# Two attention stages rebuilt: P turned by a matmul with diag(1/denominator), two value products per block, two copies of P's parts

## The chip, the cores and the metric

The kernel runs on one core of a Trainium2 chip. The metric is device time in microseconds (us) of one launch, lower is better. Engines are named as in the profile: PE multiplies matrices (PEld is its weight load), DVE and ACT are the vector and the activation engine, POOL is the third elementwise engine, SP issues DMA transfers. PE writes to PSUM, which has 8 banks of 512 f32 columns.

## The reference

Two transformer blocks in f32 on one sequence of 1024 tokens, width 1024. What matters here are their attentions.

```python
# first block: 6 query heads of 64, 2 key heads, keys within 128 tokens, a bias by distance, a sink per head
m = max(max(scores), sink); p = exp(scores - m)
p = p / (sum(p) + exp(sink - m));  out = p @ v
# second block, mixer A: 8 query heads, 2 key heads, the 128 tokens up to the query, bias table, sink
# mixer B: 8 heads, causal over all 1024 tokens; three dilated windows merged by
num = sum(w * o);  den = sum(w * s);  out = num / den
```

Around them stand a state space mixer, a Fourier mixer, projections and two or three feed-forward layers per block. Mixer B is computed as one causal softmax, with the count of windows that hold a key in its bias table.

## The kernel before, in words

**Arithmetic.** Each f32 matrix that needs its full precision is held as a high part in the type float32r and a low part, the rest; three products of parts (high high, high low, low high) stand for one product. A few matmuls take plain f32 tiles instead, for example, outside the attention, line 2011 (in `states`: 6 turns, 2 halves, 8 blocks) and line 2026.

**Stages.** Semaphores order five instruction streams, one per engine, each written out in program order. Attention "bi" (`att_bi`, first block) has 6 heads, "ab" (`att_ab`, second block) has 8 heads with a sink (mixer A) and 8 causal ones (mixer B). A *unit* is one head and one block of 128 queries: 48 units in bi with two or three key blocks, 128 in ab, 64 of them with one or two, and 64 with one to eight. Four units are a *group*; a head has two. Units are numbered by m, groups by g = m // 4.

**One unit.** PE computes the scores (`scores`, line 2331, two products, keys in two parts) two units ahead, into one of two score areas. DVE (`score`, line 2468) adds the bias and takes the row minimum of the negated scores into P's buffer `pr` (three of them). ACT (`exps`, line 2399) takes the exponential in place and its sum. PE (`turn_p`, line 2344) transposes each 128x128 block of P into PSUM bank 4 or 5, at most four blocks (a *chunk*) to a bank. ACT (`high`, line 2412) copies a chunk into `ph`, DVE (`low_`, line 2478) writes the rest into `pl`. There is one `ph` and one `pl` for a group: `high` of a group's first unit waits for `at_pv`, the value products of the group before.

**One group.** PE (`values`, line 2361) multiplies V's high and low parts with `ph` and V's high part with `pl` into bank 6, right after the last turn of the group and the turn of the next group's first unit. A V tile holds two heads side by side, so half of the 128 rows that come out are used. DVE (`denom`, lines 2486 and 2488) adds the sinks (`sinks` on ACT, line 2420) and takes reciprocals, PE (`spread`, line 2370) turns them into bank 7 by four transposes, ACT (`spread_out`, line 2425) copies them to `rr`, and DVE (`scale`, line 2497) multiplies. For every odd head ACT (`y_high`, line 2430) and POOL (`att_pool`, line 2529) split the result into the parts that the output projection reads.

**Around it.** `out_pe` (products in `rows_chunk_pe`, line 900) starts the output projection when `at_nrm` says that all groups are scaled. SP loads Q, K, bias and V for the heads (`att_load_q`, `att_load_k`, `att_load_v`), in order, and after the last split (`at_yl`) the projection's third weight chunk and later ones; POOL splits those (lines 286 and 290). In bi's first units ACT, DVE and POOL also finish the state space mixer's gate (`gated_act`, `gated_dve`, `gated_low_pool`).

Of the kernel before, what the change touches and what calls it, by code (L numbers as in the profile page):

```python
# [20 lines left out]
P = 128  # L21
# [92 lines left out]
def build(nc, t, out, last=6):  # L114

    ctx = ExitStack()
    with ctx:
# [805 lines left out]
        def out_pe(e, p):  # L923

            heads_out = 6 if p == 0 else 22
            e.wait_ge(S("at_nrm"), 12 if p == 0 else 44)
            if p == 0:
                e.wait_ge(S("gl_l"), 6)
                e.wait_ge(S("gl_h"), 6)
            for grp in range(2):  # L930
                for m in range(4):
                    g = NG_G[p][grp] + m
                    if m in (0, 3):
                        landed = heads_out - 2 if m == 0 else heads_out - 1 + grp
                        e.wait_ge(S("at_yl"), landed)
                        e.wait_ge(S("at_yh"), landed)
# [1205 lines left out]
        class Head:  # L2142
            def __init__(self, q_row, k_row, k_ver, v_col, v_ver, row, slot, half, tab, off, width, keys, sink):
                self.q_row, self.k_row, self.k_ver, self.v_col, self.v_ver = q_row, k_row, k_ver, v_col, v_ver
                self.row, self.slot, self.half, self.tab, self.off, self.width = row, slot, half, tab, off, width
                self.keys, self.sink = keys, sink

        class Att:


            def __init__(self, name, z, heads, h0, ch0, width):
                self.name, self.z, self.heads, self.h0, self.ch0 = name, z, heads, h0, ch0
                self.n = len(heads) * TT
                self.q0, self.k0, self.v0 = (144, 64, (32, 0)) if z else (0, 0, (0, 0))
# [17 lines left out]
            def last_unit(self, key, ver):  # L2172
# [5 lines left out]
        att_bi = Att("bi", 0, [Head(h * HD, 384 + h // 3 * HD, h // 3, 0, 0, h // 3 * HD, 5 + h // 2, h % 2, h, P, 3 * P, near2, h)  # L2178
                               for h in range(6)], 0, 0, 384)
        att_ab = Att("ab", 1, [Head(h * HD, 512 + h // 4 * HD, h // 4, 0, 0, h // 4 * HD, h // 2, h % 2, h, P, 2 * P, near1, 6 + h)  # L2180
                               for h in range(8)] +
                     [Head(640 + h * HD, 1152 + h * HD, 2 + h, P + h // 2 * P, 1 + h // 2, h % 2 * HD, 4 + h // 2, h % 2, 8 + h,
                           896, SEQ, causal, None) for h in range(8)], 6, len(att_bi.chunks), 1024)

        class AttMem:
            def __init__(self, s, ph, pl, kbs, q2, kh, kl, tab, v, pr):
                w = 1024 if s.qs == 1024 else 384
                scr = R2 + ((G_OUT2 if s.z else G_OUT1)[0] + 2) % NBUF * 16 * KB
                self.ph = at(f"ph_{s.name}", [P, kbs, 512], F32R, ph)
                self.pl = at(f"pl_{s.name}", [P, kbs, 512], F32R, pl)  # L2190
# [3 lines left out]
                self.v = [[at(f"{n}_{s.name}{i}", [P, TT, P], F32R, o + k * 4 * KB) for k, n in enumerate(("vvh", "vvl"))]  # L2194
                          for i, o in enumerate(v)]
                self.pr = [at(f"pr_{s.name}{i}", [P, w], F32, o) for i, o in enumerate((*pr, scr))]
                self.rr = [at(f"rr_{s.name}{i}", [P, 512], F32, scr + 4 * KB + i * 2 * KB) for i in range(2)]
                self.t = [at(f"t_{s.name}{i}", [P, 2, 512], F32, scr + 8 * KB + i * 4 * KB) for i in range(2)]

        k_ = lambda *v: [int(x * KB) for x in v]  # L2200
        mem_bi = AttMem(att_bi, 44 * KB, 0, 5, k_(24, 28), k_(32, 18), k_(36, 40), k_(67.5, 69), k_(10), k_(64, 65.5))
        mem_ab = AttMem(att_ab, 0, 16 * KB, 8, k_(32, 36), k_(40, 44), k_(48, 52), k_(56, 60), k_(64, 72), k_(80, 84))
        sk = at("sk", [P, 14], F32, R3 + 7328)
        ast = at("ast", [P, 4, 8], F32, R3 + 7392)
        NM, DEN, ES, RD = range(4)
# [67 lines left out]
        def att_load_v(e, s, a, h):  # L2273

            d = s.heads[h]
            if h and s.heads[h - 1].v_ver == d.v_ver:
                return
            if d.v_ver >= 2:
                e.wait_ge(S("at_pv"), s.h0 * 2 + s.last_unit("v", d.v_ver - 2) // 4)
            for i in range(2):  # L2280
                e.dma_start(a.v[d.v_ver % 2][i][:].bitcast(F32), vd[i][:, :, d.v_col:d.v_col + P]).then_inc(S(f"at_v{d.v_ver % 2}"), 16)

        def att_sp(e, s, a):
            for par in range(2):
                e.wait_ge(S(f"z_st{par}"), z_stores(s.z, par))
            if s.z == 0:
# [5 lines left out]
                att_load_v(e, s, a, 0)  # L2292
                e.wait_ge(S("gl_l"), 6)
# [4 lines left out]
                for h in range(2, len(s.heads)):  # L2298
                    att_load_k(e, s, a, h)
                    att_load_q(e, s, a, h)  # L2300
                return
# [5 lines left out]
        def att_first_sp(e, s, a):  # L2307
# [10 lines left out]
            att_load_v(e, s, a, 0)  # L2318

# [15 lines left out]
        def att_pe(e, s, a):  # L2335
            n, g_ = s.h0 * TT, s.h0 * 2

            def turn_p(m):
                d, b, k0, k1, chunks = s.units[m]
                e.wait_ge(S("at_exp"), n + m + 1)  # L2340
                for q, c0, c1 in chunks:
                    wait(e, S("at_lo"), s.ch0 + q - 1)
                    for k in range(c0, c1):
                        mm = e.transpose(PS[:, 4 + q % 2, (k - c0) * P:(k - c0 + 1) * P],  # L2344
                                         a.pr[m % 3][:, (k - k0) * P:(k - k0 + 1) * P], ident[:])
                    mm.then_inc(S("at_tr"), 1)

            def values(g):
                us, kb0, kb1 = s.group(g)
                d = us[0][0]  # L2350
                e.wait_ge(S("at_lo"), s.unit_end(4 * g + 3))
                e.wait_ge(S(f"at_v{d.v_ver % 2}"), s.v0[d.v_ver % 2] + 32 * (d.v_ver // 2 + 1))
                wait(e, S("at_nrm"), g_ + g)
                if s is att_bi and g == 0:
                    e.wait_ge(S("gl_s"), 3)
                vh, vl = a.v[d.v_ver % 2]
                todo = [(v, x, k) for v, x in ((vh, a.ph), (vh, a.pl), (vl, a.ph)) for k in range(kb0, kb1)]
                for i, (v, x, k) in enumerate(todo):
                    bs = [u[1] % 4 for u in us if u[2] <= k < u[3]]
                    c = slice(bs[0] * P, bs[-1] * P + P)  # L2360
                    mm = e.matmul(PS[:, 6, c], v[:, k, :], x[:, k - kb0, c], start=i == 0, stop=i == len(todo) - 1,  # L2361
                                  skip_group_check=True)
                mm.then_inc(S("at_pv"), 1)

            def spread(g):
                e.wait_ge(S("at_rd"), g_ + g + 1)
                wait(e, S("at_rc"), g_ + g)
                for k in range(4):
                    r = 4 * (g % 2) + k
                    mm = e.transpose(PS[:, 7, k * P:(k + 1) * P], ast[:, RD, r:r + 1].to_broadcast([P, P]), ident[:])  # L2370
                mm.then_inc(S("at_r"), 1)

            if s is att_ab:
                z_all_freed(e, 1)
                scores(e, s, a, 0)
                scores(e, s, a, 1)
            else:
                e.wait_ge(S("gl_s"), 2)
            for m in range(s.n):
                if m + 2 < s.n and (m % 4 or m == 0):  # L2380
                    scores(e, s, a, m + 2)
                if m % 4 or m == 0:
                    turn_p(m)
                else:
                    spread(m // 4 - 1)
                if m % 4 == 3:
                    if m + 3 < s.n:
                        scores(e, s, a, m + 3)
                        turn_p(m + 1)
                    values(m // 4)  # L2390
                if s is att_bi and 12 <= m < 12 + len(PIECES):
                    tab_pe(e, m - 12)
            spread(s.n // 4 - 1)

        def exps(e, s, a, m):
            _, _, k0, k1, _ = s.units[m]
            x, r, n = a.pr[m % 3][:, 0:(k1 - k0) * P], m % 8, s.h0 * TT
            e.wait_ge(S("at_s"), n + m + 1)
            e.activation(x, x, ACT.Exp, scale=-1.0, bias=ast[:, NM, r:r + 1], accum_out=ast[:, DEN, r:r + 1])\  # L2399
             .then_inc(S("at_exp"), 1)  # L2400

        def att_act(e, s, a):
            n, g_, p_ = s.h0 * TT, s.h0 * 2, s.h0

            def high(m):
                _, b, _, _, chunks = s.units[m]
                _, kb0, _ = s.group(m // 4)
                if m % 4 == 0:
                    wait(e, S("at_pv"), g_ + m // 4)
# [379 lines left out]
```

## Time and profile before

| | us |
|---|---|
| median of 3 runs (lowest, highest) | 3510.54 (3509.14, 3513.67) |
| profiled execution | 3517.96 |
| its span | 3516.2 |
| PE busy | 3244.8 (92%) |
| PEld busy | 2633.6 (75%) |
| DVE busy | 1805.5 (51%) |
| POOL busy | 1656.6 (47%) |
| ACT busy | 1213.0 (34%) |

The span runs from the first instruction to the last. Busy times are sums over a program of many stages, and matmuls overlap one another, so PE's number is no measure of how full PE is. What follows from a stage is read in that stage.

### The profile page before, as it was taken

Reading aid. Unit: us, or ns where it says so; the run is one execution under the profiler, and the core shown is the slowest. Engines: PE = TensorE matmul, PEld = TensorE weight load, DVE = VectorE, ACT = ScalarE, POOL = GpSimd, SP = SyncE. Lnnn points to the kernel's source line nnn. Section 1 sums busy time; section 2 is a strip of 40 time slices with the busy share of each in tenths; the row PEclk is TensorE's granted clock in tenths of the full one; section 3 lists DMA queues with packets and bytes.
Section 4 is the critical chain, followed back from the end, with each engine's and each line's share of the span. In section 5 each row is a group of like instructions: output and inputs, shape, how many; then the busy total and the mean of one; then the engine's idle time right before and its main releaser. Section 6 shows DMA issues by size and latency. Waiting matters only on the chain.

```text
span 3516.2 us, 40420 instructions
## 1 busy us (share of the span) xinstructions
PE 3244.8 (92%) x15143; PEld 2633.6 (75%) x15143; DVE 1805.5 (51%) x2429; ACT 1213.0 (34%) x2329; POOL 1656.6 (47%) x1159
## 2 busy tenths in 40 slices
PE   6978889899999999999999999888898999999987
PEld 3865568677777787788887888866677788887875
DVE  6879662878885225655522131365526655532133
ACT  3135362444442113333412130265513334312132
POOL 3321116655557667644476642210056644476652
PEclk8989899999999999999999999998899999999998
DMA  5524414322324432223245234444242223245232
GB/s 189 117 99 137 122 49 174 126 90 72 123 75 147 185 122 78 85 78 126 72 161 209 96 124 138 150 109 120 60 165 67 86 78 126 72 161 211 104 125 86
DMA packets 286911, 414.58 MB, mean 118 GB/s; under 512 B 26536, under 2 KB 211051, under 8 KB 285589
## 3 DMA queue, kind: packets, MB, share of 16 engines
q1 hardware_dynamic: 218968, 240.41, 22.8%
q10 hardware_dynamic: 62812, 154.67, 11.6%
q0 software_dynamic: 4960, 17.22, 1.5%
q8 instruction: 108, 1.77, 0.2%
q14 instruction: 63, 0.51, 0.1%
HBM read 324.79 MB, written 93.75 MB: 119 GB/s over the span
## 4 chain that ended last, share of the span: by engine, by line
PE 71%; DVE 15%; ACT 7%; issue 4%; DMA 2%; ACTq 1%; POOL 1%; SPq 0%; DVEq 0%; POOLq 0%
PE PS L900 63%; PE PS L2361 4%; DVE pl_ab L2478 1%; DVE cset L1340 1%; DVE ss L1216 1%; DVE cset L1338 1%; DMA w_raw<-ffn_w_down 1%; DVE pt L769 1%; PE PS L836 1%; ACT ph_ab L2412 1%; PE PS L2344 1%; DVE h_lo L894 1%; ACT pr_ab L2399 1%; ACT act L743 1%; DVE cset L1452 1%
## 5 line engine op out<-in xcount | busy, mean ns | idle before, releaser
L1244 POOL TENSOR_TENSOR sl<-ss,sh 128x512 fp32r<-128x512 f32 x300 | 436.4, 1460 | 478.6 <-ACT sh L1231 477.4
L290 POOL TENSOR_TENSOR w_lo<-w_raw,w_hi 128x512 fp32r<-128x512 f32 x460 | 641.0, 1425 | 16.0
L286 POOL CAST w_hi<-w_raw 128x2048 fp32r<-128x2048 f32 x115 | 226.9, 1973 | 658.1 <-DMA w_raw<-w_in 200.3
L1452 DVE TENSOR_TENSOR cset<-cset,PS 128x512 f32<-128x512 f32 x360 | 236.3, 684 | 403.2 <-PE PS L900 355.7
L900 PE MATMUL PS<-h_hi,sh 128*128 128x512 f32 x960 | 378.8, 395 | 27.2 <-ACT cset L1390 25.3
L900 PE MATMUL PS<-h_lo,sh 128*128 128x512 f32 x960 | 376.3, 392 | 0.0
L900 PE MATMUL PS<-h_hi,sl 128*128 128x512 f32 x960 | 376.2, 392 | 0.0
L971 DVE TENSOR_TENSOR a_lo<-aT,a_hi 128x1024 fp32r<-128x1024 f32 x66 | 104.2, 1582 | 487.6 <-ACT a_hi L968 487.6
L900 PE MATMUL PS<-w_hi,a_hi 128*128 128x512 f32 x1056 | 329.3, 393 | 19.6 <-POOL w_lo L290 14.8
L1231 ACT ACTIVATE sh<-ss 128x512 fp32r<-128x512 f32 x285 | 180.1, 632 | 478.5 <-DVE ss L1216 478.2
L900 PE MATMUL PS<-w_lo,a_hi 128*128 128x512 f32 x1056 | 328.1, 392 | 0.0
L900 PE MATMUL PS<-w_hi,a_lo 128*128 128x512 f32 x1056 | 327.6, 391 | 0.0
L1216 DVE TENSOR_TENSOR ss<-sr 128x512 f32<-128x512 f32 x300 | 315.1, 1051 | 1.0 <-PE PS L900 1.0
L900 PE MATMUL PS<-x_hi,sh 128*128 128x512 f32 x720 | 280.5, 390 | 3.9 <-POOL sl L1244 2.3
L900 PE MATMUL PS<-x_hi,sl 128*128 128x512 f32 x720 | 280.1, 389 | 0.0
L900 PE MATMUL PS<-x_lo,sh 128*128 128x512 f32 x720 | 280.1, 389 | 0.0
L968 ACT ACTIVATE a_hi<-aT 128x1024 fp32r<-128x1024 f32 (+1 forms) x66 | 69.8, 1061 | 523.7 <-PE PS L900 510.9
L900 PEld LDWEIGHTS PS<-w_hi,a_hi 128*128 128x128 f32 x1056 | 200.0, 190 | 63.1 <-POOL w_lo L290 16.1
L900 PEld LDWEIGHTS PS<-h_hi,sh 128*128 128x128 f32 x960 | 181.8, 189 | 73.2 <-POOL sl L1244 21.5
L900 PEld LDWEIGHTS PS<-w_lo,a_hi 128*128 128x128 f32 x1056 | 200.2, 190 | 42.0
L900 PEld LDWEIGHTS PS<-w_hi,a_lo 128*128 128x128 f32 x1056 | 200.1, 189 | 42.1
L900 PE MATMUL PS<-h_hi,w_hi 128*128 128x512 f32 x562 | 211.7, 411 | 12.4 <-DVE h_lo L894 11.9
(362 smaller groups left out, 6348.6 us busy)
## 6 DMA issues: line engine op xcount, KB each, us to landing
w_raw<-ffn_w_down SPq DMA_DIRECT2D x88, 512.0 KB, 4.2
sr<-ffn_w_gu SPq DMA_DIRECT2D x80, 512.0 KB, 5.1
ad<-cset ACTq DMA_DIRECT2D x66, 512.0 KB, 3.1
w_raw<-w_down SPq DMA_DIRECT2D x44, 512.0 KB, 4.3
xs<-px ACTq DMA_DIRECT2D x40, 512.0 KB, 2.6
sr<-w_up SPq DMA_DIRECT2D x40, 512.0 KB, 5.1
aT<-ad ACTq DMA_DIRECT2D x3, 5632.0 KB, 17.2
w_raw<-w_out SPq DMA_DIRECT2D x32, 512.0 KB, 4.4
```

The costliest lines, as they stand in the source:

```text
L286: e.tensor_copy(w_hi[b][:, 0:n], w_raw[b][:, 0:n]).then_inc(S("w_hi"), 1)
L290: op = e.tensor_tensor(w_lo[b][:, s], w_raw[b][:, s], w_hi[b][:, s].bitcast(F32), ALU.subtract)
L743: e.activation(act1[:], src, ACT.Square, accum_out=stat[:, 0, T:T + 1]).then_inc(S("n_sq"), 1)
L769: e.scalar_tensor_tensor(b.tmp[:], src, stat[:, 2, T:T + 1], b.g[:], ALU.mult, ALU.mult)\
L900: mm = e.matmul(o, a[ai], b[bi], start=start and first, stop=stop and end, skip_group_check=shared)
L968: e.activation(a_hi[b][:], src, ACT.Copy).then_inc(S("a_hi"), 1)
L971: e.tensor_tensor(a_lo[b][:], src, a_hi[b][:].bitcast(F32), ALU.subtract).then_inc(S("a_split"), 1)
L1216: e.tensor_tensor(s.sum[p][:], s.part(c, k0, n0), s.part(c, k1, n1), op).then_inc(S("s_sum"), 1)
L1231: e.activation(s.hi[p][:], src, ACT.Copy).then_inc(S("s_hi"), 1)
L1244: e.tensor_tensor(s.lo[p][:], src, s.hi[p][:].bitcast(F32), ALU.subtract).then_inc(S("s_op"), 1)
L1452: e.tensor_tensor(out, out, PS[:, b, :], op).then_inc(S("s_ev"), 1)
L2361: mm = e.matmul(PS[:, 6, c], v[:, k, :], x[:, k - kb0, c], start=i == 0, stop=i == len(todo) - 1, skip_group_check=True)
```

## The change

P is turned by a plain matmul of `pr` (weights) with `dg`, a diagonal of 1/denominator that POOL makes for each unit from the identity; so P comes out turned and divided. The sink's term joins the exponential as one more column of `pr`. A V tile now holds one head's high part in one half of the columns and its low part in the other, which half holds which depending on the head; one product with `ph` and one with `pl` give four terms in the two halves of bank 6, and ACT (`y_part`) and DVE (`y_sum`) add the halves. `ph` and `pl` have two copies, P's buffers are four, turned chunks go round three banks (4, 5, 7), scores are issued three units ahead, and a group's value products come after the second turn of the next group. The loops on the five engines change with that, and `out_pe` waits per bank.

```diff
 def out_pe(e, p):
-            e.wait_ge(S("at_nrm"), 12 if p == 0 else 44)
+                        e.wait_ge(S("at_yl"), done - 2 if m == 0 and grp == 0 else done - 1 + grp)
                     rows_chunk_pe(e, g, g % NBUF, from_tiles(2 * m, grp),
-                                  ("n_tmp", p * 8) if grp else None,
+                                  ("n_tmp", p * 8) if grp else ("at_ad", [2 * done - 1, 2 * done - 1, 2 * done - 1, 2 * done]),
...
 def att_load_v(e, s, a, h):
+                r = (d.half + i) % 2 * HD
+                e.dma_start(a.v[d.v_ver % 2][:, :, r:r + HD].bitcast(F32), vd[i][:, :, d.v_col:d.v_col + HD])\
+                 .then_inc(S(f"at_v{d.v_ver % 2}"), 16)
...
 def turn_p(m):
-                e.wait_ge(S("at_exp"), n + m + 1)
+                e.wait_ge(S("at_dg"), n + m + 1)
                 for q, c0, c1 in chunks:
-                    wait(e, S("at_lo"), s.ch0 + q - 1)
+                    if q >= 3:
+                        e.wait_ge(S("at_lo"), s.ch0 + q - 2)
...
-                        mm = e.transpose(PS[:, 4 + q % 2, (k - c0) * P:(k - c0 + 1) * P],
-                                         a.pr[m % 3][:, (k - k0) * P:(k - k0 + 1) * P], ident[:])
+                        mm = e.matmul(PS[:, TURN_BANK[q % 3], (k - c0) * P:(k - c0 + 1) * P],
+                                      a.pr[m % 4][:, (k - k0) * P:(k - k0 + 1) * P], a.dg[m % 2][:], start=True, stop=True)
...
 def values(g, part, parts):
+                    wait(e, S("at_ad"), g_ + g)
-                todo = [(v, x, k) for v, x in ((vh, a.ph), (vh, a.pl), (vl, a.ph)) for k in range(kb0, kb1)]
+                todo = [(x, k) for k in range(kb0, kb1) for x in (a.ph[g % 2], a.pl[g % 2])]
...
 def att_pe(e, s, a):
...
             for m in range(s.n):
+                if m + 3 < s.n:
+                    scores(e, s, a, m + 3)
+                turn_p(m)
+                if m > 4 and m % 4 == 1:
+                    values(m // 4 - 1, 0, 1)
...
 def att_act(e, s, a):
...
+            def y_part(g):
+                e.wait_ge(S("at_pv"), g_ + g + 1)
+                wait(e, S("at_yl"), s.h0 + (g // 4 - 1) * 2 + g % 2 + 1 if g >= 4 else 0)
+                r, o = (slice(h * HD, (h + 1) * HD) for h in (d.half, 1 - d.half))
+                e.activation(a.t[g % 2][r], PS[o, 6, :], ACT.Copy).then_inc(S("at_yp"), 1)
...
+                if m + 2 < s.n:
+                    exps(e, s, a, m + 2)
                 high(m)
+                if m % 4 == 0 and m >= 8:
+                    y_part(g - 2)
...
 def att_dve(e, s, a):
...
+            def share(m):
+                e.wait_ge(S("at_exp"), n + m + 1)
+                e.reciprocal(ast[:, RD, m % 8:m % 8 + 1], ast[:, DEN, m % 8:m % 8 + 1]).then_inc(S("at_rd"), 1)
+            def y_sum(g):
+                e.wait_ge(S("at_yp"), g_ + g + 1)
+                e.tensor_tensor(a.t[g % 2][r], PS[r, 6, :], a.t[g % 2][r], ALU.add).then_inc(S("at_ad"), 1)
...
+                if m + 1 < s.n:
+                    share(m + 1)
+                if m + 3 < s.n:
+                    score(m + 3)
                 low_(m)
+                if m % 4 == 0 and m >= 8:
+                    y_sum(m // 4 - 2)
...
 def att_pool(e, s, a):
...
+            def diagonal(m):
+                e.wait_ge(S("at_rd"), n + m + 1)
+                if m >= 2:
+                    e.wait_ge(S("at_tr"), s.unit_end(m - 2))
+                e.tensor_scalar(a.dg[m % 2][:], ident[:], ast[:, RD, m % 8:m % 8 + 1], None, ALU.mult).then_inc(S("at_dg"), 1)
+            for m in range(s.n):
+                diagonal(m)
+                if s is att_bi and 2 <= m < 8:
+                    gated_low_pool(e, m - 2)
+                if m % 4 == 3 and m >= 8 and (m // 4 - 2) % 4 >= 2:
+                    y_low(m // 4 - 2)
```

`spread`, `spread_out`, `sinks`, `denom` and `scale` are gone. In a sink's head `score` also copies the sink into the last column of `pr`.

## Rows read from the trace of the kernel before

**Rows 1.** the chain that ended last, whole kernel: start us, us, what
```profile
...
436.21 2.40 PE PS L2361 x15
...
479.21 2.37 PE PS L2361 x15
...
522.24 4.21 PE PS L2361 x15
528.79 88.81 PE PS L900 x384
...
2274.76 1.96 PE PS L2361 x15
...
2362.55 1.96 PE PS L2361 x15
...
2382.20 4.89 PE PS L2361 x24
...
2429.61 4.96 PE PS L2361 x24
...
2545.96 6.37 PE PS L2361 x24
2554.27 35.69 PE PS L900 x156
...
```

**Rows 2.** list of waits in 424-529, 2262-2366, 2366-2553: us, times, longest
```profile
...
ACT ph_bi L2412 <- PE PS L2361: 23.0, 10, 4.0
...
ACT ph_ab L2412 <- PE PS L2361: 28.9, 16, 2.7
...
ACT ph_ab L2412 <- PE PS L2361: 58.7, 15, 7.1
...
```

**Rows 3.** three stretches: length, busy us of each engine, granted clock, DMA, GB/s
```profile
...
436.20:522.20 86.00, 71.16 (x417) 54.83 (x417) 55.47 (x164) 56.31 (x165) 10.98 (x9) 0.96 0.20 50
2274.70:2362.50 87.80, 69.02 (x462) 57.21 (x462) 58.15 (x212) 58.20 (x204) 8.68 (x7) 0.96 0.38 95
2382.20:2546.00 163.80, 136.46 (x722) 110.81 (x722) 91.56 (x221) 89.68 (x213) 8.96 (x7) 0.88 0.35 89
...
```

**Rows 4.** groups by shape, ACT: count, busy us, mean ns, idle before
```profile
...
L2412 ACT ACTIVATE ph_ab<-PS 128x256 fp32r<-128x256 f32 x72 | 27.3, 379 | 14.5 <-PE PS L2361 14.4
...
L2425 ACT ACTIVATE rr_ab<-PS 128x512 f32<-128x512 f32 x32 | 19.2, 600 | 11.4 <-PE PS L2370 11.0
...
```

**Rows 5.** groups by shape, DVE
```profile
...
L2478 DVE TENSOR_TENSOR pl_ab<-PS,ph_ab 128x256 fp32r<-128x256 f32 x72 | 30.4, 422 | 17.6 <-ACT ph_ab L2412 16.7
...
L2497 DVE TENSOR_TENSOR t_ab<-PS,rr_ab 64x512 f32<-64x512 f32 x32 | 22.0, 687 | 8.1 <-ACT rr_ab L2425 7.5
...
L767 DVE RECIPROCAL stat<-stat 128x1 f32<-128x1 f32 x48 | 7.7, 160 | 186.5 <-ACT stat L746 186.5
...
```

**Rows 6.** timeline of a causal head: start us, us, instructions
```profile
...
2437.40 0.63 PE L2344 MATMUL PS<-ident,pr_ab 128*128 128x128 f32 x4
...
```

**Rows 7.** instructions of line 2011: count, ns min/median/max, first and last start
```profile
...
L2011 PE MATMUL PS<-uT,gT x192: 274/275/421, 230.8 to 378.0; 128*128 128x128 f32 x192
...
```

**Rows 8.** timeline of PE, 399 to 400.3
```profile
...
399.25 1.06 PE L2026 MATMUL PS<-av,oo 128*128 128x128 f32 x8
...
```

**Rows 9.** short stretches, columns as in group 3
```profile
...
2445.00:2447.00 2.00, 0.23 (x2) 0.26 (x3) 1.94 (x6) 1.62 (x4) 0.00 (x0) 0.96 0.30 43
2447.00:2449.00 2.00, 1.88 (x9) 1.59 (x7) 0.68 (x3) 1.10 (x3) 0.00 (x0) 0.50 1.07 266
...
399.10:400.20 1.10, 1.10 (x11) 1.02 (x10) 0.00 (x0) 0.00 (x0) 0.00 (x0) 1.00 0.00 0
...
```

**Rows 10.** groups by shape, POOL
```profile
...
L2529 POOL TENSOR_TENSOR h_lo<-t_ab,h_hi 128x512 fp32r<-128x512 f32 x16 | 20.4, 1278 | 289.8 <-ACT h_hi L2430 289.8
...
L365 POOL TENSOR_SCALAR_AFFINE_SELECT ident<-ident 128x128 f32<-128x128 f32 x1 | 0.3, 294 | 0.2 <-POOL cst L364 0.2
...
```

**Rows 11.** timeline of POOL behind the second attention
```profile
...
2566.95 5.04 POOL L290 TENSOR_TENSOR w_lo<-w_raw,w_hi 128x512 fp32r<-128x512 f32 x4
...
```

More of the change, by code:

```diff
@@ L2142, in build, with __init__ @@
         class Head:
[L2143 removed]
+            def __init__(self, q_row, k_row, k_ver, v_col, v_ver, slot, half, tab, off, width, keys, sink):
                 self.q_row, self.k_row, self.k_ver, self.v_col, self.v_ver = q_row, k_row, k_ver, v_col, v_ver
[L2145 removed]
+                self.slot, self.half, self.tab, self.off, self.width = slot, half, tab, off, width
                 self.keys, self.sink = keys, sink
@@ L2275, in att_load_v @@
             d = s.heads[h]
-            if h and s.heads[h - 1].v_ver == d.v_ver:
+            if d.v_ver in [s.heads[k].v_ver for k in range(h)]:
                 return
@@ L2346, in turn_p, with values @@
                     mm.then_inc(S("at_tr"), 1)
-            def values(g):
+            def values(g, part, parts):
                 us, kb0, kb1 = s.group(g)
                 d = us[0][0]
[L2351 to L2356, printed above, removed]
-                todo = [(v, x, k) for v, x in ((vh, a.ph), (vh, a.pl), (vl, a.ph)) for k in range(kb0, kb1)]
-                for i, (v, x, k) in enumerate(todo):
+                if part == 0:
+                    e.wait_ge(S("at_lo"), s.unit_end(4 * g + 3))
+                    e.wait_ge(S(f"at_v{d.v_ver % 2}"), s.v0 + 32 * (d.v_ver // 2 + 1))
+                    wait(e, S("at_ad"), g_ + g)
+                todo = [(x, k) for k in range(kb0, kb1) for x in (a.ph[g % 2], a.pl[g % 2])]
+                for i in range(part * len(todo) // parts, (part + 1) * len(todo) // parts):
+                    x, k = todo[i]
@@ L2359, in values @@
                     bs = [u[1] % 4 for u in us if u[2] <= k < u[3]]
                     c = slice(bs[0] * P, bs[-1] * P + P)
-                    mm = e.matmul(PS[:, 6, c], v[:, k, :], x[:, k - kb0, c], start=i == 0, stop=i == len(todo) - 1,
+                    mm = e.matmul(PS[:, 6, c], a.v[d.v_ver % 2][:, k, :], x[:, k - kb0, c], start=i == 0, stop=i == len(todo) - 1,
                                   skip_group_check=True)
[L2363 to L2371, printed above, removed]
+                if part == parts - 1:
+                    mm.then_inc(S("at_pv"), 1)
@@ L2466, in score @@
                 e.wait_ge(S("at_qk"), n + m + 1)
-                low = 3e30 if d.sink is None else nsk[:, d.sink:d.sink + 1]
-                e.tensor_tensor_reduce(out=a.pr[m % 3][:, 0:w], in0=PSr[:, m % 2 * s.qs:m % 2 * s.qs + w],
+                low = 3e30
+                if d.sink is not None:
+                    low = nsk[:, d.sink:d.sink + 1]
+                    e.tensor_copy(a.pr[m % 4][:, w:w + 1], low)
+                e.tensor_tensor_reduce(out=a.pr[m % 4][:, 0:w], in0=PSr[:, m % 2 * s.qs:m % 2 * s.qs + w],
                                        in1=a.tab[m // TT % 2][:, j0:j0 + w], scale=-0.125, scalar=low, op0=ALU.add,
```

163 lines of the change are left out of this document (65 added, 98 removed).

## The prediction

> **What bounds the kernel now.** I began with the page, where PE (the matmul engine) is busy nearly all the time, which says little, as the stages differ. The profiled execution took 3517.96 us, 1.8 more than its span and 7.4 more than the median of the three timed runs (3510.54); I make the sum against 3517.96 and carry the difference over to the median. The change touches only the two attention stages and the joins behind them, so the question is what bounds those, not the whole.
>
> The chain that ended last shows where value products begin [rows 1]. Their starts give the pitch. First attention ("bi"): 436.21 to 522.24 is 11 groups, 7.82 us each. Second attention, first half (8 heads with one or two key blocks, "window"): 2274.76 to 2362.55 is 14 groups, 6.27 each. Second half (8 causal heads with one to eight key blocks, two groups a head): 2382.20 to 2545.96 is 7 heads, 23.4 each. In all some 94 + 100 + 187 = 381 us.
>
> The list of waits names what spoils these stretches: ACT, about to write the high part of P, waits for the value products, 23.0, 28.9 and 58.7 us [rows 2], 111 us together. There is one copy of P's parts, so the first unit of the next group can't be split before the last product of this group is done. DVE follows ACT, so both stand still while PE multiplies, and PE then stands while they split. In the three stretches no engine is full [rows 3]: of 163.8 us in the causal one, DVE is busy 91.6, ACT 89.7, PE 136.5 (matmuls overlap in that number), at a granted clock of 0.88, that is about 24% of it at the lower of the two levels.
>
> **The change, part by part.**
>
> *A third of the value products goes.* One weight tile holds V's high part in one half of its columns and its low part in the other; two products per block (ph, pl) give all four terms. A causal head's upper group issues 24 products in 4.96 us [rows 1], 0.207 each; 16 would take 3.3. Its lower group goes from 12 to 8 at about 0.165 (an estimate between the 0.207 of 512 columns and the 0.13 of a window group, 15 in 1.96 [rows 1]). So 4.6 us a head instead of about 6.9.
>
> *The turned reciprocals go*: four transposes per group (about 0.4 us of PE), their copy on ACT (0.60, [rows 4]) and the product with it (0.69, [rows 5]). In their place come y_part (ACT, half the partitions, 512 columns: I take the 0.60 of the copy) and y_sum (DVE: the 0.69 again). Nothing is won on ACT or DVE here.
>
> *The transposes of P become matmuls with a diagonal.* This is the dear part. A transpose is one record: 4 blocks in 0.63 us [rows 6], less a tail of about 0.27, is 0.09 to 0.12 each. Where this kernel multiplies two plain f32 tiles, the trace shows two records per call: line 2011 is called 6 x 2 x 8 = 96 times and has 192 matmul records [rows 7]. At the full clock 8 records of that kind (line 2026) take 1.06 us, less the same tail of 0.275 over 7 intervals 0.112 each [rows 8, 9]. So a block costs 0.225 instead of about 0.10: 540 blocks (132 + 120 + 288) x 0.125 = 67 us of PE time added, more than the removed products save (about 18 us in the causal heads, some 20 in the other groups, and 18 of reciprocals). Whether it shows depends on PE being what each stretch waits for.
>
> *New work per unit.* DVE: one reciprocal (0.16, [rows 5]) and, in heads with a sink, one copy of a column, which I take to cost the same; away go the sums and reciprocals of each group. POOL: the identity times a column. The trace has no such instruction; below is the 0.29 of a select over the same 128x128, above the 1.28 of a 128x512 subtract [rows 10]. I take 0.3, as the tile is the same size; the upper end is a rival below. POOL has only the 1.28 us subtracts in these stages, 11.0 us of 86 at most [rows 3]; six of them now stand between bi's early diagonals, 1.58 a unit, still within bi's 1.7 a unit. So the diagonal costs its place in the chain and no more.
>
> *Double buffering and the later value products.* Now value products of group g are issued after the second unit of group g+1. They wait for y_sum(g-1), which comes after the split of the first unit of group g+1. Behind them on PE stand the scores three units ahead and the next unit's turn; DVE waits for those. The old stall goes; this is what is late next. I follow the loop from the turn of one group's first unit to that of the next:
>
> - window: high 0.38, y_part 0.60, y_sum 0.69, four hand-overs of about 0.05, together 1.9; value products 8 to 10 x 0.13 = 1.1 (3.0); scores 0.25 (3.2); turn of two blocks 0.45 + 0.15 tail (3.8); high 0.38 (4.2); low 0.42 (4.6, [rows 4, 5]); the reciprocal two units on 0.16 and its diagonal with two hand-overs 0.4 (5.2); its turn 0.6: 5.8. Against 6.27: 0.47 x 16 = 7.5 us.
> - bi, with three blocks in most units: the same loop is about 6.8. Its later groups run at (522.24 - 479.21) / 6 = 7.17 and the average of 7.82 has work of other stages mixed in, which stays. 0.4 x 12 = 5 us.
> - causal: PE's own work is longer than the loop. Scores: 72 tiles of 128 columns at the products' rate are 3.7, and 4.4 with the short ones; turn 36 x 0.225 = 8.1; values 4.6: 17.1 us a head. DVE: 91.56 / 7 = 13.1 [rows 3], less 2 x 0.17, plus 8 x 0.16: 14.0; ACT stays at 12.8. PE waits twice a head for y_sum, 0.9 and 0.6 by the same loop: 18.6. For the clock I leave 1.5 us a head at the lower level, which costs 0.75: 19.4. Against 23.4: 4.0 x 8 = 32 us.
>
> *The clock.* When PE had 0.23 us of work between 2445 and 2447, the granted clock fell to 0.50 for the next 2 us, 1.88 of them busy with transposes and scores [rows 9]. The Trainium skill (TensorE: Matmul & The Clock Gate, Part 4) says that transposes don't count as activity for the gate. By this row one can't say if it was the transposes or the idle time before. By that rule the plain matmuls in their place would hold the full level, and my allowance would be nil.
>
> *The joins.* Bi ends 522.24 to 528.79, the second attention 2545.96 to 2554.27 [rows 1]. The output projection no longer waits for reciprocals, their copy and the product, since the projection's first tiles use other banks: I leave 2.8 and 4.2 of value products, saving 3.7 and 4.1, less a dearer last turn (0.3 and 1.0). 6.5 us. The projection's third weight chunk is loaded after the last y_low: split at 2572.0 now [rows 11], used from 2554.27 + 2 x 11.1 = 2576.5 (88.81 us for 8 chunks). Against the start of the projection y_low comes about 1.6 later than now, so 3 of the 4.5 us of slack stay. Longer first units (reciprocal, diagonal, dearer turn) cost some 0.75 at each start: 1.5.
>
> *V's loads*: a tile of its own for each causal head, in DRAM rows half as long. On SP each waits for the last value products of the head two before, which now end in the second unit of the head between; behind it stand the next head's loads of K and Q, which wait for that head's last scores anyhow, three units before its end. So SP is not held up, and V has over half a head (10 us) to land; hidden. If not, a head would wait for the rest of one load.
>
> Sum: 7.5 + 5 + 32 + 6.5 - 1.5 = 49.5. 3517.96 - 50 = 3468; at the median, 3510.54 - 50 = 3460.
>
> **The rivals.**
>
> 1. *The waits for y_sum are covered and each stretch runs at its fullest engine*: window DVE 58.15 / 14 = 4.15, less 0.4, plus 4 x 0.32, 5.0 a group (20 us won); bi DVE 5.9 (23 won); causal PE 17.1 (50 won); joins 6.5. 100 us: 3411. For: two copies, three banks and four P buffers give slack. Against: DVE's order puts y_sum behind the split of the same unit, so PE can't have bank 6 sooner. 0.13.
> 2. *The clock stays at its full level*, as plain matmuls fill PE's idle time. 8 x 0.75 = 6 won, and in the other two stretches, at 0.96 now, up to 3.5 each: 3450. This is what the cited rule would make of it. For: PE would have work for some 17 of 19 us a head. Against: PE still waits for y_sum. 0.12.
> 3. *The diagonal takes 1.28 instead of 0.3.* Reciprocal, diagonal, turn, high and low of a unit follow one another within two units: in the window 0.16 + 1.28 + 0.6 + 0.38 + 0.42 + 0.3 = 3.1, 1.57 a unit, just the present pitch; bi wins 0 to 3, causal about 25, joins 5: 3480. 0.10.
> 4. *Slower: the dear turns run at the lower clock level.* Then a block costs 0.45, and 540 x 0.225 = 121 us come on top of the forecast. It decides from 50 / 121 = 41% of the blocks at the lower level; at 60% the time is 3460 + 73 = 3533. For: 24% of the causal stretch is at that level now, and it is there that turns stand [rows 3, 9]. Against: PE had then been idle, and would be less so. 0.08.
> 5. *The change moves the waits and no more*: the products one group later just block PE where they blocked ACT. 3504 to 3518. Against: the loop above gives less than the present pitch in each stretch. 0.05.
>
> **How the numbers follow.** The forecast has 0.50, the rivals 0.13, 0.12, 0.10, 0.08 and 0.05; 0.02 is for what I have not thought of. The time is the forecast's, 3460. Its own range, from the unknown diagonal (0.2 to 0.6) and clock allowance (0 to 1.5 a head), is 3440 to 3478. The range of 8 in 10 must take in rivals 2 and 3 and most of rival 1, so 3405 to 3500; left out are rivals 4 and 5 and what lies below. A measurement of this kernel tells about 0.2%, 7 us, from no change. Faster than 3503.5: forecast and rivals 1 to 3 with the rest, 0.87; same 0.05; slower 0.08.
>
> **What the profile after would show.** ACT's wait for the value products near nil (it was 111 us). Line of the turn: two records per block, 1080, with pitch near 0.112. Pitches near 5.8 (window), 7.3 (bi) and 19.4 (causal); PE waiting for y_sum ahead of the value products, once per group, some 0.5 to 1 us. POOL's diagonal near 0.3 us, 176 of them. Granted clock in the causal stretch over 0.9. I am wrong if the turn has one record per block (then PE is less loaded and causal heads come near 16 us), if the diagonal is over 1 us, or if the clock falls under 0.85 there.

## The result, and the profile after

The changed kernel takes 3483.39 us (median of 4 runs, 3479.64 to 3484.28) beside 3512.11 for the kernel before on the same chip: ratio 0.9916, 95% interval 0.9899 to 0.9933, a gain of 28.7 us where 50 were forecast. The direction and the range of 3405 to 3500 held, the forecast's own range of 3440 to 3478 did not; the size is off by two fifths.

The profiled execution gained 38.4 us of span. Some 8 of that lies outside both attention stages (before the first of them 4.9), and the start of the first stage wanders by 8 us (412.3 to 420.3) in the runs below, whose code ahead of it is the same. So I compare the stages by themselves: first attention from the 36 GLU products that open it (at 418.67 before, 413.82 after) to its output projection, 110.1 us before and 107.7 after; second attention from its first score (2257.82 and 2248.98) to its projection, 296.5 and 268.7. Together 30.2 us won; by the ratio it is 29.5. The forecast had 7.7 and 41.8.

First the chain of the profiled execution after, as in [rows 1]: value products of three window groups, then of three causal upper groups (start us, us, what).

```profile
2294.16 2.06 PE PS L2367 x10
2301.97 1.12 PE PS L2367 x8
2307.87 2.10 PE PS L2367 x10
...
2380.38 3.27 PE PS L2367 x16
2399.50 3.28 PE PS L2367 x16
...
2513.02 4.86 PE PS L2367 x16
2517.88 2.12 PE PS L900 x9
```

A causal head takes 19.12 us (2380.38 to 2399.50), 4.3 less than before, beside the 19.4 of the forecast. Window heads take 12.4 to 13.9 (13.7 from 2294.16 to 2307.87), where before took 12.5 and the forecast 11.6. The loss is there: from its first value products to the first causal ones the window stage takes 108.7 us, and 101.3 before. Stretches after, columns as in [rows 3]: four single window groups, then 14 of them together, and the causal heads from the second on.

```profile
2269.40:2275.85 6.45, 4.58 (x35) 4.09 (x35) 4.41 (x22) 4.21 (x14) 2.41 (x4) 1.00 0.10 30
2275.85:2281.76 5.91, 4.21 (x31) 3.64 (x31) 4.12 (x21) 4.00 (x15) 2.41 (x4) 1.00 1.03 231
2288.21:2294.16 5.95, 4.44 (x30) 3.72 (x31) 4.44 (x24) 4.56 (x15) 3.66 (x5) 1.00 0.33 80
2294.16:2301.97 7.81, 6.14 (x34) 5.65 (x35) 4.42 (x22) 4.31 (x14) 2.41 (x4) 0.78 0.42 88
...
2263.26:2355.88 92.62, 68.17 (x450) 60.69 (x450) 61.30 (x296) 60.80 (x189) 41.21 (x62) 0.92 0.41 96
2380.38:2513.02 132.64, 122.72 (x823) 110.72 (x823) 93.77 (x254) 92.21 (x208) 40.04 (x60) 1.00 0.43 104
```

Two things are to be seen. At the full clock two groups take 6.45 + 5.91 = 12.36 us, 6.18 each, hardly under the 6.27 of before. Even that is no gain, for the 6.27 has two groups of before with a low clock in it:

```profile
2293.12:2300.17 7.05, 5.92 (x31) 5.23 (x32) 4.10 (x16) 3.94 (x15) 0.08 (x1) 0.76 0.20 51
2330.86:2338.28 7.42, 5.90 (x31) 5.18 (x31) 4.15 (x16) 4.35 (x17) 1.08 (x1) 0.78 0.24 60
```

The other twelve groups of before take 6.1 on average, so that at the same clock the new loop is no shorter than the old one. And four groups of the window run at a mean granted clock of 0.78 to 0.79 and take 7.8 to 8.0 instead of 6.45: ten value products take 2.06 us there instead of 1.34, so part of the group stands at the lower level (1.2 GHz). In the causal stretch it is the other way: 0.88 before, 1.00 after.

The chain through one group at the full clock shows the loop:

```profile
2269.40 1.34 PE PS L2367 x10
2270.74 0.29 PE PS L2335 x2
2271.04 0.46 PE PS L2351 x4
...
2271.53 0.93 issue
...
2272.52 0.61 POOL dg_ab L2523
...
2273.17 0.73 PE PS L2351 x4
...
2273.98 0.38 ACT ph_ab L2411
...
2274.39 0.60 ACT t_ab L2420
...
2275.02 0.70 DVE t_ab L2486
...
2275.85 1.13 PE PS L2367 x8
```

It is the prediction's loop, piece by piece: products, scores, turn, then 0.93 in which ACT and DVE do high, low and reciprocal (forecast 0.96), the diagonal, the next turn, high, y_part, y_sum. Only the diagonal is wrong, 0.61 for 0.3. The instructions of the turn and of the diagonal (count, ns min/median/max, first and last start), and the list of waits:

```profile
L2351 PE MATMUL PS<-dg_ab,pr_ab x816: 270/275/581, 2255.0 to 2510.5; 128*128 128x128 f32 x164
...
L2351 PE MATMUL PS<-dg_bi,pr_bi x264: 270/275/582, 424.4 to 517.9; 128*128 128x128 f32 x132
...
L2523 POOL TENSOR_SCALAR dg_ab<-ident,ast x128: 602/602/605, 2254.4 to 2507.9; 128x128 f32<-128x128 f32 x128
```
```profile
ACT ph_ab L2411 <- PE PS L2351: 68.8, 81, 3.2
...
PE PS L2351 <- POOL dg_ab L2523: 20.0, 25, 2.4
...
PE PS L2367 <- DVE t_ab L2486: 18.4, 27, 2.2
...
ACT t_ab L2420 <- PE PS L2367: 4.4, 1, 4.4
```

816 + 264 = 1080 records, two for each block, as forecast. In the second attention ACT waits for value products once, 4.4 us, at its end; in the first once, 1.2 us; over both it was 111 [rows 2]. It waits for the turn instead, and PE's turn for the diagonal, and PE's products for y_sum.

### The profile page after: what moved, and what is told of

Its sections match the earlier page's. It is cut to its first block, busy times and chain, and to the rows that moved or that the text cites. A ratio compares the mean times of both kernels' runs of the same rounds, so it can differ in the third digit from the quotient of the medians.

```text
span 3477.8 us, 41117 instructions
## 1 busy us (share of the span) xinstructions
PE 3218.8 (93%) x15279; PEld 2637.8 (76%) x15279; DVE 1821.6 (52%) x2645; ACT 1222.3 (35%) x2301; POOL 1763.2 (51%) x1335
## 2 busy tenths in 40 slices
DMA packets 307715, 416.72 MB, mean 120 GB/s; under 512 B 59624, under 2 KB 231851, under 8 KB 306389
## 4 chain that ended last, share of the span: by engine, by line
PE 71%; DVE 15%; ACT 5%; issue 5%; DMA 2%; POOL 2%; ACTq 1%; SPq 0%; DVEq 0%; POOLq 0%
PE PS L900 63%; PE PS L2351 2%; PE PS L2367 2%; DVE pt L769 1%; DVE cset L1337 1%; DVE ss L1213 1%; DVE cset L1335 1%; DMA w_raw<-ffn_w_down 1%; PE PS L836 1%; PE PS L2335 1%; ACT act L743 1%; DVE cset L1449 1%; DVE h_lo L894 1%; ACT act L791 1%; ACT cset L1413 1%
## 5 line engine op out<-in xcount | busy, mean ns | idle before, releaser
L900 PEld LDWEIGHTS PS<-w_hi,a_lo 128*128 128x128 f32 x1056 | 199.9, 189 | 41.8
L900 PE MATMUL PS<-h_hi,w_hi 128*128 128x512 f32 x562 | 210.7, 409 | 12.9 <-DVE h_lo L894 12.4
```

What stands on the lines that cost most here:

```text
L900: mm = e.matmul(o, a[ai], b[bi], start=start and first, stop=stop and end, skip_group_check=shared)
```

## The experiments

Theory 1: the loop with a diagonal of 0.60 took the window's and the first attention's gain. Theory 2: the clock did. Theory 3: PE's wait for y_sum did. Each run was timed against the kernel before on its own chip. Stage times of the profiled execution as defined above:

| run | first attention | second | both | ratio to before (95%) |
|---|---|---|---|---|
| before | 110.1 | 296.5 | 406.6 | 1 |
| changed | 107.7 | 268.7 | 376.4 | 0.9916 (0.9899 to 0.9933) |
| e1 reciprocal early | 104.2 | 255.0 | 359.2 | 0.9888 (0.9873 to 0.9903) |
| e2 y_sum early | 107.4 | 266.5 | 373.9 | 0.9933 (0.9919 to 0.9946) |
| e3 PE filled, 2 products | 109.6 | 268.6 | 378.2 | 0.9935 (0.9921 to 0.9948) |
| e4 both early | 100.9 | 244.0 | 344.9 | 0.9844 (0.9831 to 0.9858) |
| e5 transposes | 105.4 | 262.3 | 367.7 | 0.9904 (0.9889 to 0.9918) |
| e6 diagonal on DVE | 107.6 | 268.6 | 376.2 | 0.9929 (0.9917 to 0.9941) |
| e7 e4, diagonal on DVE | 101.1 | 247.9 | 349.0 | 0.9838 (0.9825 to 0.9851) |
| e8 e4, PE filled, 1 product | 101.0 | 242.5 | 343.5 | 0.9821 (0.9808 to 0.9834) |
| e9 e4, DVE in the window | 101.5 | 237.9 | 339.4 | 0.9818 (0.9801 to 0.9836) |
| e10 third product | 117.2 | 287.5 | 404.7 | 1.0000 (0.9990 to 1.0010) |
| e11 e4 with one copy | 129.0 | 310.4 | 439.4 | 1.0100 (1.0080 to 1.0119) |
| e12 diagonal twice | 122.3 | 291.7 | 414.0 | 1.0027 (1.0015 to 1.0039) |

Two cautions. The changed kernel, e3 and e6 run the same first attention and have 107.7, 109.6 and 107.6 for it, so a difference of 2 us in a stage is not to be read. And on the chip of e1 to e4 the kernel before took 3502.9, 9 us less than on that of the changed kernel: by their ratios these four gain 6 to 9 us less than by their stages.

**The reciprocal a unit earlier (e1).**

```diff
-                if m + 1 < s.n:
-                    share(m + 1)
                 if m + 3 < s.n:
                     score(m + 3)
+                if m + 2 < s.n:
+                    share(m + 2)
                 low_(m)
```

> The reciprocal of a unit is issued by DVE one unit earlier, ahead of the low part of the unit two before it, so that POOL's diagonal no longer waits behind high and low. Theory 1 (the loop turn, high, low, reciprocal, diagonal at 0.60, turn is what the window and bi lost): PE's waits for the diagonal fall by more than half, a window head from 13.8 us to 12.4 (8 heads, 11 us won), bi wins 5 and 4 more at its start: 20 us under the changed kernel, 3463. Theory 2 (the clock that falls once per window head is the loss): the head stays within 0.4 us of 13.8; only bi's start wins: 3478. Theory 3 (the value products' wait for y_sum sets the group's pitch): at most 6 us won, 3477.

The two stages together get 17 us shorter; by the ratio it is 10. In the window it is 12.1 us (108.7 to 96.6). The chain of a window group (2272.03 to 2277.52, 5.49 us) now has no diagonal in it, but scores and exponentials of a later unit:

```profile
2272.03 1.13 PE PS L2367 x8
...
2273.45 0.46 PE PS L2351 x4
...
2274.84 0.31 DVE pr_ab L2465
...
2276.06 0.60 ACT t_ab L2420
...
2276.68 0.70 DVE t_ab L2486
...
2277.52 1.35 PE PS L2367 x10
```

The groups at full clock take 5.49 and 5.88, 11.37 a head, the forecast's 11.6. So theory 1 holds for the loop, which gives some 7.4 of the 12.1 us (0.99 a pair, 15 groups). The first attention wins 3.5, almost nothing of it at its start, where 4 were expected. But two other groups of this run still take 7.1 and 7.3, at a clock of 0.76 and 0.77, where the changed kernel had five such groups: theory 2's part is there too, and not all undone.

**y_part and y_sum two units earlier (e2), and both (e4).**

```diff
-                if m % 4 == 0 and m >= 8:
-                    y_sum(m // 4 - 2)
+                if m % 4 == 2 and m >= 6:
+                    y_sum(m // 4 - 1)
```

(likewise y_part on ACT)

> y_part and y_sum of a group come two units earlier (after the third unit of the group in whose second unit the products stand), so that the next value products find bank 6 free. Theory 1 (diagonal's loop): PE's wait for y_sum, about 0.75 us a group, goes, but half of it comes back as wait for the diagonal: 10 us won, 3473. Theory 2 (clock): 0 to 10 us, and the granted clock in the window stays at 0.87. Theory 3 (y_sum sets the pitch): 0.75 x 44 groups and what stands behind it, 30 us won, 3453; window head under 12.5.

> The edits of the two runs above that move the reciprocal and y_part with y_sum, together. Theory 1: both waits go, the window runs near its fullest engine plus hand-overs: a head 11.4, bi 6.8 a group; 35 us won, 3448. Theory 2 (clock): with less idle time before the value products the clock may hold; if it doesn't, a head stays over 13 and no more than 15 us are won, 3468. Theory 3: as the y_sum run alone, 3453. Causal heads are bound by PE's own work in all of them: 19.1 less the 0.4 us of wait for y_sum at most.

Alone it gives 2.5 us in the stages and no gain in the ratio: theory 3 falls. With the reciprocal early it gives 14 us beyond e1, for the two waits had stood in each other's shadow. PE's waits in the second attention show it (total us, times, longest), in e1, then e2, then e4:

```profile
PE PS L2367 <- DVE t_ab L2486: 24.7, 31, 2.2
PE PS L2351 <- POOL dg_ab L2524: 7.1, 21, 2.4
```
```profile
PE PS L2351 <- POOL dg_ab L2522: 35.8, 39, 2.3
```
```profile
PE PS L2351 <- POOL dg_ab L2523: 7.2, 19, 2.4
```

In the changed kernel PE waited 20.0 us for the diagonal and 18.4 for y_sum. In e1 the first falls to 7.1 and the second grows to 24.7; in e2 the second is gone and the first grows to 35.8; in e4 only 7.2 of the first is left. In the causal heads it takes both edits: 19.1 us in the changed kernel, in e1 and in e2, 17.7 in e4.

**PE filled in the window (e3, e8).**

```diff
+                if s is att_ab and m < 8 * TT:
+                    for _ in range(2):
+                        e.matmul(PSr[:, 512:640], ident[:], ident[:], start=True, stop=True)
                 e.wait_ge(S("at_dg"), n + m + 1)
```

> In the window stage PE multiplies the identity by itself twice per unit, 0.45 us, into a bank that nothing reads, ahead of its wait for the diagonal: 29 us of PE work more over 64 units, no dependence added. Theory 2 (clock): the granted clock of the window rises from 0.87 to over 0.95 and a head falls from 13.8 to 12.5 or less in spite of the added work: 10 us won, 3473. Theory 1 (diagonal's loop): the clock may rise, but a head stays at 13.8 or grows by up to 8 x 0.45 less the waits: 0 to 15 us lost, 3483 to 3498. Theory 3: no gain, 0 to 15 us lost.

> Reciprocal and y_sum early, and one product of the identity with itself per unit in the window ahead of the wait for the diagonal (0.225 us of PE). In the run with both early four window groups in sixteen take 6.5 to 7.1 us, the others 5.4 to 5.9. Theory 2's part (clock): these long groups go, 4 to 5 us won over that run, ratio 0.983. If what makes them long isn't the clock they stay, and up to 64 x 0.225 us are lost, ratio 0.984 to 0.988.

The window stage of the changed kernel, of e3 and of e8, each from its first value product that follows the start to the first causal one:

```profile
2263.26:2371.97 108.71, 83.00 (x542) 74.06 (x542) 72.89 (x330) 72.12 (x215) 47.29 (x71) 0.92 0.45 106
```
```profile
2268.01:2375.97 107.96, 97.70 (x776) 91.72 (x774) 73.93 (x328) 71.72 (x215) 47.32 (x71) 1.00 0.44 107
```
```profile
2254.67:2350.49 95.82, 84.38 (x660) 78.30 (x658) 74.23 (x332) 71.98 (x219) 47.97 (x72) 1.00 0.51 119
```

The 0.87 of the expectations holds for the middle of the changed kernel's window (2300 to 2340); the whole of it has 0.92. With the added products the clock is 1.00 throughout and no group is long any more: in e3 all pairs take 13.3. That is 0.9 more than a pair at full clock without them, so what the clock gave back the added work took, and the 10 us expected by theory 2 did not come. With one product beside both early edits (e8) the long groups of e4 (6.5 to 7.1) go, and the window falls from 97.8 to 95.8. So the clock is a part of the loss, but holding it up by added work wins no more than 2.0 us of the window in e8 and 0.8, too little to be told from nothing, in e3, beside the 12.1 of e1.

**Transposes instead of the two-record matmul (e5).**

```diff
-                        mm = e.matmul(PS[:, TURN_BANK[q % 3], ...],
-                                      a.pr[m % 4][...], a.dg[m % 2][:], start=True, stop=True)
+                        mm = e.transpose(PS[:, TURN_BANK[q % 3], ...], a.pr[m % 4][...], ident[:])
```

> The changed kernel with P turned by transposes against the identity again, still behind the wait for the diagonal (the division by the denominators is left out of the result). It prices the two-record matmul. Theory 1 (causal heads are bound by PE's own work): a block costs 0.11 instead of 0.225, 36 blocks a head, so a causal head falls from 19.1 to about 15 us, where DVE (14.0) comes next; the window, where PE waits for the diagonal, keeps about 12.4 to 13.8 a head: 30 to 40 us under the changed kernel, ratio about 0.981. Theory 3 (waits for y_sum and the diagonal set the causal pitch too): a causal head loses no more than 1.5 us, 12 us in all, ratio 0.988.

This kernel leaves out the division. Theory 1 was wrong here, and theory 3's bound of 1.5 us a head is what came. One causal head, changed kernel and e5:

```profile
2380.38:2399.50 19.12, 17.89 (x120) 16.16 (x121) 13.44 (x38) 13.20 (x31) 4.82 (x8) 1.00 0.57 138
```
```profile
2402.36:2420.00 17.64, 14.30 (x84) 11.46 (x85) 13.66 (x40) 13.54 (x33) 7.33 (x10) 1.00 0.63 153
```

PE is 3.6 us less busy a head, near the 4.1 estimated, but the head is only 1.5 shorter: PE then stands 1.6 us in the wait for the diagonal and 1.1 in that for y_sum (0.9 and 0.2 in the head of the changed kernel). And the window grows from 108.7 to 111.3, at a granted clock of 0.71:

```profile
2264.56:2375.84 111.28, 83.93 (x412) 71.29 (x411) 73.42 (x331) 73.49 (x219) 47.24 (x71) 0.71 0.43 103
```

So the plain matmul costs less than its PE time, and part of its price comes back as clock.

**The diagonal on DVE (e6, e7, e9).**

```diff
                 e.reciprocal(ast[:, RD, ...], ast[:, DEN, ...]).then_inc(S("at_rd"), 1)
+                e.wait_ge(S("at_rd"), n + m + 1)
+                if m >= 2:
+                    e.wait_ge(S("at_tr"), s.unit_end(m - 2))
+                e.tensor_scalar(a.dg[m % 2][:], ident[:], ast[:, RD, ...], None, ALU.mult).then_inc(S("at_dg"), 1)
```

(in the second attention; its POOL instruction goes)

> The changed kernel with the second attention's diagonals made by DVE right behind the reciprocal, in the order as it is, instead of POOL at 0.60: the diagonal has about the 0.3 us of the prediction's sum (from the 0.29 of DVE's 128x128 subtract) and no hand-over. Theory 1: a window head falls from 13.8 (12.4 where the clock holds) to 11.6, the prediction's 5.8 a group; causal within 0.5 us of 19.1; bi as it was: 10 to 17 us won, ratio 0.987 to 0.989. Theory 2 (clock): heads stay over 13 with a clock of 0.87, less than 5 us won.

> Reciprocal and y_sum early, and the second attention's diagonals on DVE. Theory 1: with the reciprocal early the diagonal is hidden already, so that a cheaper one gives nothing more: within 4 us of the run with both early (ratio 0.9844); DVE gets 0.3 x 128 = 38 us more work, which is hidden in causal heads (DVE 14.0 + 2.4 of 17.6) and may cost 0.1 to 0.3 a unit in the window, up to 10 us lost.

> Reciprocal and y_sum early everywhere; the diagonal on DVE (0.33 us, as measured) in the eight window heads alone, on POOL in the causal heads, where DVE's made them longer. From the runs before: window 93 us (with DVE) instead of 98, causal 130 instead of 139: 5 us under the run with both early, ratio 0.983. If DVE in the window only shifts the loss to the head that follows, within 2 us of 0.9844.

Instructions of the diagonal's line in e6:

```profile
L2486 DVE TENSOR_SCALAR dg_ab<-ident,ast x128: 285/286/915, 2255.6 to 2508.8; 128x128 f32<-128x128 f32 x128
```

0.286 on DVE, 0.602 on POOL. Yet e6 is a miss: window pairs at full clock take 12.1 instead of 12.4, causal heads 19.8 instead of 19.1, and the sum is nil. On DVE the diagonal stands in the same queue as low, reciprocal and the next scores, so that cheaper need not be earlier; how much of the 0.3 us this takes back in the window no run separates. With both early, DVE wins 5 us in the window and loses 9 in the causal heads (e7); used in the window alone it gives the fastest of the kernels here (e9), level with e8 within the intervals.

**Three products per block (e10).**

```diff
-  todo = [(x, k) for k in range(kb0, kb1) for x in (a.ph[g % 2], a.pl[g % 2])]
+  todo = [(x, k) for k in range(kb0, kb1) for x in (a.ph[g % 2], a.pl[g % 2], a.pl[g % 2])]
```

> The changed kernel with three value products per block again (the low part's product is issued twice, so its share counts double in the result). It prices the third of the products that the change removed. Theory P (the causal gain is the removed products, since PE's own work sets that pitch): a causal head from 19.1 to 21.4 (8 x 0.207 + 4 x 0.165 more), 18 us; window 0.65 and bi 0.8 a group in the loop, 20 us: ratio 1.000 to 1.003, the whole gain gone. Rival B (the gain is the second copy of P's parts, the products are hidden behind waits): at most 10 us lost, ratio under 0.9945, causal head under 20.

The whole gain goes, as theory P said: a causal head takes 21.3 (21.4 expected), a window pair 13.4. PE's idle time in a causal head is the same as in the changed kernel, 1.23 us (19.12 - 17.89 there):

```profile
2394.94:2416.24 21.30, 20.07 (x132) 18.11 (x133) 13.53 (x38) 13.20 (x31) 4.83 (x8) 1.00 0.51 124
```

The window as a whole is 1.2 us longer than in the changed kernel, though each pair at full clock is 1.0 longer: it has a granted clock of 1.00 and no long groups.

```profile
2275.95:2385.90 109.95, 83.66 (x615) 74.78 (x614) 72.76 (x330) 71.86 (x215) 47.37 (x71) 1.00 0.44 105
```

**One copy of P's parts (e11)**, with a group's products right behind the turn of its own last unit, beside both early edits.

```diff
-                if m > 4 and m % 4 == 1:
-                    values(m // 4 - 1, 0, 1)
+                if m % 4 == 3:
+                    values(m // 4, 0, 1)
-                if m % 4 == 0 and m >= 8:
-                    e.wait_ge(S("at_pv"), g_ + m // 4 - 1)
+                if m % 4 == 0 and m >= 4:
+                    e.wait_ge(S("at_pv"), g_ + m // 4)
```

(and ph[1], pl[1] for every group)

> The run with both early, but with one copy of P's parts and a group's value products behind the turn of its own last unit, as in the kernel before. It prices the double-buffering and the later products, with the same instructions. Theory B: ACT's wait for the products is back; per group PE stands for high and low of the last unit (about 1 us) and ACT and DVE for the products: window 1.4 a group, bi 1.4 a group, causal 2.5 a head, 60 us lost, ratio 1.001. Rival P (the removed products carried the gain): at most 20 us lost, ratio under 0.990.

95 us are lost against e4, where theory B expected 60, and the low clock is back (0.78 in the window, 2291.58 to 2416.50, where e4 has 0.93; 0.95 from there to the end of the stage, where e4 has 1.00). So the gain has two carriers, and the change needs each: without the cheaper products (e10) it stands at the time of before, without the second copy and the later products that it allows (e11) above it, even with both early edits.

**The diagonal twice (e12)**, the second behind the first.

```diff
+                e.tensor_scalar(a.dg[m % 2][:], ident[:], ast[:, RD, ...], None, ALU.mult).then_inc(S("at_d0"), 1)
+                e.wait_ge(S("at_d0"), n + m + 1)
                 e.tensor_scalar(a.dg[m % 2][:], ident[:], ast[:, RD, ...], None, ALU.mult).then_inc(S("at_dg"), 1)
```

> The changed kernel with each diagonal made twice by POOL, the second behind the first: 1.2 to 1.3 us instead of 0.60. It prices one diagonal in the loop. The prediction's loop has one diagonal per group of four units between the turns that follow one another: 0.65 more a group in window and bi, 28 groups, 18 us; causal heads, PE-bound for the most part, at most 0.5 a head: ratio 0.9916 + 0.005 to 0.006, 0.997. Rival A (two diagonals per group stand in the chain, every second unit): 1.3 a group, 36 us and some 10 in the causal heads, ratio 1.003 to 1.005. Rival C (the diagonal is hidden, the clock made the loss): under 8 us, ratio under 0.994.

37.6 us more, nearest to rival A. Window groups at full clock, without and with a y_low on POOL:

```profile
2288.10:2295.26 7.16, 4.87 (x35) 4.16 (x35) 4.49 (x22) 4.23 (x14) 4.80 (x8) 1.00 0.16 40
2295.26:2302.09 6.83, 4.71 (x30) 3.77 (x31) 4.20 (x21) 3.99 (x15) 4.79 (x8) 1.00 0.92 208
2302.09:2310.08 7.99, 5.00 (x34) 4.21 (x35) 4.70 (x23) 4.75 (x16) 6.02 (x9) 1.00 0.24 65
```

Against 12.36 a pair grows by 1.6 (the first two rows) to 2.5 (the last two), that is 0.8 to 1.2 a group for 0.65 of diagonal: with y_low's 1.28 POOL has 6.0 us of work in a group, and there more than one diagonal stands in the chain. A part of the growth is the clock's again: the window's is 0.85 here, 0.92 in the changed kernel.

## Why the prediction was right and wrong

Right: ACT's wait for products goes, and the wait for y_sum that takes its place on PE is as named (18.4 us in 27 waits, 0.68 each, where 0.5 to 1 a group was forecast). Causal heads: 19.1 for 19.4, with the removed products worth 2.2 of it (e10; 2.3 in the sum). That the heads come so near is in part luck, for the parts differ: PE's own work is 17.9 busy where I had 17.1, PE is idle 1.2 for 1.5, and the clock costs nothing where I had allowed 0.75. Nor is the idle time all for y_sum, as I had it. PE's waits in the stretch of seven causal heads:

```profile
PE PS L2351 <- POOL dg_ab L2523: 5.1, 6, 0.9
PE PS L2367 <- DVE t_ab L2486: 4.4, 11, 2.2
```

Also right: two records per block, and their PE time. Value products behind the last turn of the second attention take 4.86 us, 4.2 in the sum.

Wrong in size: 30.2 for the 49.5 us of the sum.

- *"I take 0.3, as the tile is the same size"*: the diagonal takes 0.60. The select it was taken from is another operation. In the window's loop it makes 5.8 into 6.18, 6.1 us over 16 groups. In the first attention the later groups take 7.47 (478.04 to 515.37, five groups), where the loop had 6.8 and before 7.17; with the reciprocal early they take 6.9, with both early 6.7. That stage won 2.4 us and not 7.7. Rival 3 had the mechanism with too low a price: a diagonal of 1.28 would not have given 3480, as e12 with about 1.25 is slower than before.
- *"For the clock I leave 1.5 us a head at the lower level"*, in the causal stretch alone. It fell in the window, four times for about 1.45 us, with a fifth long group of 7.31: 7 us. The window's 0.96 [rows 3] was read as a property of the stage; the runs have 0.92 with two products per block and 1.00 with the third put back (e10). And the loop was held against the wrong pitch: the 6.27 has two groups at a low clock in it, and at the full clock before took 6.1, so that 5.8 would have won 0.3 a group and not 0.47.
- The causal heads gave 2.2 more than forecast (8 x 4.27). That leaves some 3 us of the second attention: its first value products come 14.3 us after its first scores, 11.4 before, and the last window group takes 8.8 where before took 8.0. The first is in part the later place of the products, by one unit; no run here explains the rest.

At the first attention's start the price of the diagonal shows on POOL, whose six subtracts of 1.27 us stand between the diagonals there. The chain runs over both at some 2.2 us a unit, where the prediction had 1.58, within 1.7. With the diagonal twice (e12) the first value products come 2.3 us later still.

```profile
431.37 0.58 POOL dg_bi L2523
431.95 0.41 issue
...
432.41 1.27 POOL h_lo L1975
```

Rival 2 cited the Trainium skill (TensorE: Matmul & The Clock Gate, Part 4): transposes don't count as activity. The runs agree in part: with nothing but transposes in place of matmuls the window's clock falls from 0.92 to 0.71 (e5), and the causal clock rose to 1.00. But e5 also halves the turn's records on PE, so that it can't tell the kind of work from its amount, and e11 has 0.78 in the window with plain matmuls. By itself the rule would have had the window's clock rise as well, and there it fell from 0.96 to 0.92, with two products per block where there had been three.

Rival 4, turns at the lower level, showed in the window's long groups, but in no causal head. Rival 1 had more room than I gave it: e9 wins 67 us in the stages with the same products and turns, in another order and with the window's diagonals on DVE. The places of the reciprocal and of y_sum in DVE's order were the obstacle, more than the diagonal's price: e4 wins 31.5 us over the changed kernel with diagonals of 0.60.

## What to carry to other kernels

When a step is added to a loop of hand-overs, ask first if what it needs can be issued before the loop's longest wait: moving a 0.15 us reciprocal one unit up won 17 us of stage time (10 by the ratio), while halving the diagonal behind it won none. Two waits that shadow each other must be tested together (2.5 us and 17 apart, 31.5 together). Price PE work taken out of a stage with its clock: here the window had 0.92 with two products per block, 1.00 with three.

## What was not expected of the hardware

- The same f32 tensor_scalar over 128x128: 602 ns on POOL, 286 on DVE; a select over 128x128 on POOL had 294.
- 14 to 29 us of matmuls that nobody reads held the window's granted clock at 1.00 (0.93 and 0.92 without) and cost the second attention nothing: with 14 it is 1.5 us shorter, with 29 the same. What sets apart the groups in which the clock falls these rows don't show: the groups before them look like others.
- DMA packets under 512 B rose from 26,536 to 59,624 with V's rows half as long, and in no list of PE's waits in the attention stages does a load of V appear.
